# Four dummy products of TensorE ahead of the first rows instead of 22, and none in the router's chain

## The edit

The loop of dummy products at the start runs 4 times instead of 22. The helper `keep_warm` and its three calls between the router's logits and ranks are gone; each wrote a 128x256 product to a bank that was overwritten later. All else is as it was.

```diff
-WARM_UP = 22
+WARM_UP = 4
...
             pe.wait_ge(j_row, 1)
-            def keep_warm(n):
-
-                for _ in range(n):
-                    M.matmul(ps[0][:, 0:T], ident[:, :], bgu[:, 0:T], start=True, stop=True)
-
             logit_parts(1, 0)
-            keep_warm(1)
             pe.wait_ge(s_sel, 1)
             b = into(pe, "rank0")
             filled(M.matmul(b[:, 0:NE], prefix[:, :], sel[:, 0, :], start=True, stop=True), "rank0")
             turn_raw(3)
-            keep_warm(1)
             logit_parts(1, 1)
             logits(1)
 
-            keep_warm(1)
             job_biases()
             pe.wait_ge(s_sel, 2)
```

## The computation

```python
h = rms_norm(x, mix_norm[l])
proj = h @ w_in[l]
...
x = x + memory_cross_attention(...)          # ends with o @ w_xo
h = rms_norm(x, moe_norm[l])
logits = h @ w_router + b_router
top_val, top_idx = lax.top_k(logits, 4)
top_w = softmax(top_val)
for e in range(32):
    gu = h @ w_gate_up[e] + b_gate_up[e]
    gate = minimum(gu[:, :1024], 7.0); up = clip(gu[:, 1024:], -7.0, 7.0)
    act = (up + 1.0) * (gate * sigmoid(1.702 * gate))
    y = y + combine[:, e:e+1] * (act @ w_down[e] + b_down[e])
```

## The kernel as it stood

| what | value |
|---|---|
| time, median of 3 runs | 1284.18 us (1284.13 to 1284.59) |
| the profiled execution, its own time | 1283.76 us |
| its span | 1282.0 us |
| PE busy | 1216.9 us, 95% of the span |
| DMA over the span | 348 GB/s on the mean; 427 to 430 GB/s in most slices from 384 us on |
| chain that ended last | PE 62%, DMA 33% |
| granted clock of TensorE | 0.989 on the mean |
| first weight tile | issued at 1.73 us, landed 9.7 us later |

### One profiled run, no edit

How to read it: one execution, slowest core, us unless ns; L and a number is a source line. 1 busy time by engine, 2 the same in 40 slices (tenths; PEclk the granted TensorE clock), 3 DMA queues, 4 the chain that set the end, 5 groups by cost and what they waited for, 6 DMA issues and landing times.

```text
span 1282.0 us, 13854 instructions
## 1 busy us (share of the span) xinstructions
PE 1216.9 (95%) x5738; PEld 590.8 (46%) x5738; DVE 344.6 (27%) x669; ACT 158.1 (12%) x296; POOL 41.6 (3%) x73
## 2 busy tenths in 40 slices
PE   8999999999999999999999999999999999999998
PEld 7687796468444343343333334333433333343422
DVE  2647653402132213122130303020211203031202
ACT  3353321013111000010000000000100000000001
POOL 4100220000000000000000000000000000000000
PEclk9999999999999999999999999999999999999999
DMA  8634410282879999999999999999999999999996
GB/s 259 226 103 144 148 67 1 88 318 93 366 308 427 429 427 427 427 428 427 427 428 427 427 427 429 426 428 428 426 428 428 426 429 426 428 427 427 429 420 251
DMA packets 56955, 445.73 MB, mean 348 GB/s; under 512 B 12504, under 2 KB 12536, under 8 KB 31416
## 3 DMA queue, kind: packets, MB, share of 16 engines
q1 hardware_dynamic: 53848, 444.69, 83.9%
q10 hardware_dynamic: 3040, 0.08, 0.1%
HBM read 443.69 MB, written 1.07 MB: 347 GB/s over the span
## 4 chain that ended last, share of the span: by engine, by line
PE 62%; DMA 33%; SPq 2%; DVE 1%; issue 1%; ACT 1%; POOL 0%; DVEq 0%; POOLq 0%; ACTq 0%
DMA ring<-in_w_down_dram 21%; PE ps L2054 16%; PE ps L2009 12%; PE ps L1443 9%; DMA kvx<-in_w_down_dram 6%; PE ps L1948 4%; PE ps L1450 4%; DMA kvx<-in_w_gate_up_dram 3%; DMA work<-in_w_down_dram 3%; PE ps L1677 2%; PE ps L1750 2%; SPq L471 2%; PE ps L1955 1%; PE ps L1531 1%; PE ps L2019 1%
## 5 line engine op out<-in xcount | busy, mean ns | idle before, releaser
L2009 PE MATMUL ps<-ring,work 128*64 128x512 f32 x1248 | 282.1, 607 | 18.9 <-DMA ring<-in_w_gate_up_dram 18.8
L2009 PEld LDWEIGHTS ps<-ring,work 128*64 128x64 f32 x1248 | 92.2, 140 | 205.6 <-issue 195.6
L1360 DVE TENSOR_TENSOR xs<-xs,ps 128x512 f32<-128x512 f32 x64 | 44.0, 688 | 400.0 <-PE ps L1955 400.0
L2054 PE MATMUL ps<-ring,work 128*64 128x512 f32 x608 | 136.8, 596 | 6.7 <-DMA ring<-in_w_down_dram 5.0
L2009 PE MATMUL ps<-early,work 128*64 128x512 f32 x208 | 95.1, 611 | 8.0 <-DMA kvx<-in_w_gate_up_dram 7.9
L2009 PE MATMUL ps<-kvx,work 128*64 128x512 f32 x208 | 95.2, 612 | 0.0
L2009 PE MATMUL ps<-rowsT,work 128*64 128x512 f32 x192 | 86.4, 604 | 7.6 <-DMA work<-in_w_gate_up_dram 7.6
L909 ACT ACTIVATE work<-ps 128x512 f32<-128x512 f32 x32 | 19.1, 597 | 570.3 <-DVE ps L1373 570.3
L1443 PE MATMUL ps<-rowsT,ring 128*128 128x256 f32 x384 | 84.4, 380 | 3.2 <-DVE rowsT L977 3.2
L2009 PE MATMUL ps<-work 128*64 128x512 f32 x192 | 86.6, 604 | 0.0
L2054 PEld LDWEIGHTS ps<-ring,work 128*64 128x64 f32 x608 | 42.6, 137 | 81.2 <-issue 73.5
(11 more groups left out here) (314 smaller groups left out, 1209.3 us busy)
## 6 DMA issues: line engine op xcount, KB each, us to landing
ring<-in_w_gate_up_dram SPq DMA_DIRECT2D x78, 2048.0 KB, 36.1
ring<-in_w_down_dram SPq DMA_DIRECT2D x36, 2048.0 KB, 35.7
early<-in_w_gate_up_dram SPq DMA_DIRECT2D x12, 2048.0 KB, 35.2
kvx<-in_w_gate_up_dram SPq DMA_DIRECT2D x12, 2048.0 KB, 39.6
rowsT<-in_w_gate_up_dram SPq DMA_DIRECT2D x12, 2048.0 KB, 35.1
work<-in_w_gate_up_dram SPq DMA_DIRECT2D x12, 2048.0 KB, 39.5
ring<-in_w_in_dram SPq DMA_DIRECT2D x7, 2048.0 KB, 9.7
work<-in_w_down_dram SPq DMA_DIRECT2D x6, 2048.0 KB, 39.4
```

The costliest lines, as they stand in the source:

```text
L1360: V.tensor_tensor(dst, dst, ps[banks[tb]][:, :], ALU.add).then_inc(j_add, 1)
L2009: ins = M.matmul(ps[b][r, :], hgT[:, k, r], w[a][:, kk, WIDE * b:WIDE * b + WIDE], start=False, stop=(k == KD - 1))
L2054: ins = M.matmul(ps[4 + b][r, :], actT[:, k, r], w[a][:, kk, WIDE * b:WIDE * b + WIDE], start=False, stop=(k == KF - 1))
```

## Measured

The kernel needs nearly the same time, 0.19% more.

Over 20 executions of each kernel the changed one takes 1287.03 us at the median (1284.15 to 1288.6) and the one before 1284.2 us (1283.17 to 1285.11). The ratio is 1.0019, 95% interval 1.0013 to 1.0026: slower by about 2.5 us. The spread has grown from 1.9 us to 4.5 us. The 20 times of the changed kernel lie in groups, three at 1284.15 to 1284.34 us, seven at 1285.07 to 1286.56 and ten at 1287.49 to 1288.6. The execution profiled after took 1288.11 us (span 1286.1 us), one of the long ones; 2.5 us is the difference of the means, and this trace shows over 4. One execution of the kernel before, beside the first four experiments, took 1570.18 us at a mean granted clock of 0.753 and is left out of every mean as a slow run.

What follows compares the result with a forecast made beforehand. TensorE was taken to bound the start and most waits until the weight stream restarts near 370 us. The sum was 1284.2 + 1.1 (start) - 0.2 (router) = 1285.1 us, 8 times in 10 between 1283.0 and 1289.2.

Steps and rivals of the forecast that it cites:

- the case that was called the less likely one: Router: TensorE's clock drops without the products, about 3.5 us more, giving 1288.6 us; slower by over 0.2% had chance 0.32.
- the router's part of the sum: Router's stretch: leaving out the three products gains 0.2 us, entered as -0.2 us.
- The start: First projection: starts 0.8 us earlier with four dummies, loses 1.9 us at half pace, costing about 1.1 us.
- The transport to the end: From the weight stream's restart near 370 us: a shift at the start or in the router reaches the end almost whole.
- the term: Start of the kernel: four dummies instead of 22 cost about 1.1 us.
- The router's likeliest case: Router's stretch: only the first dummy stands before something awaited, the other two fill waits; a gain of 0.2 us.
- the other side: Ranks, gather and first expert products run partly at half pace: about 3.5 us more; slower by over 0.2% had chance 0.32.
- The 0.2 us of gain: Router: the first dummy, 0.70 us, precedes something awaited, but VectorE is busy for most of it; gain 0.2 us.

Runs made afterwards that it cites:

- the first four experiments: Each against the kernel before: four dummies alone, 1284.9 us; router's products left out alone, 1285.6 us; three products in one place, 1283.2 us; 14 dummies, 1283.5 us.

## Looking back

### Why the prediction held in its range, and which steps missed

The prediction was 1285.1 us with a range of 1283.0 to 1289.2, most likely within 0.2%. The median of 1287.03 us lies in it, and the ratio of 1.0019 is at the very edge of 0.2%. The likeliest value was 1.9 us too low. That the range held is owed to its width, which took in the case that was called the less likely one; the router's part of the sum had the wrong sign.

**Main cause.** The change lets TensorE's clock stand at half in two stretches whose time reaches the end whole, and by the means and the traces the larger is the router's. With the router's three products left out alone the kernel took 1285.6 us on the mean, 1.5 us above before; with the 22 dummies cut to four alone, 1284.9 and 1284.5 us in two comparisons, 0.8 and 0.35 us above. All three executions profiled without the router's products have the clock at 0.50 there, none of the three profiled with 22 or 4 dummies and the products at their old places has. With 14 dummies and the products at their old places it was at 0.50 for a shorter time, so the products make the fall rarer and don't prevent it. In the long executions the gather (16 records) takes 3.76 us in place of 2.02, and the first 32 records of the experts' products 8.02 in place of 7.02.

**The start: right, as one case of several.** Said was that the turns would run at the slow pace from 7.3 us on, the first projection would start near 12.2 us and lose 1.9 us to the slow pace, a cost of 1.1 us. The trace has 7.35 us, 12.02 us and 16.09 instead of 14.05 us, a cost of 1.02 us. That is one case of several: with four dummies the projection took between 14.05 us (full pace throughout) and 16.20 us and ended between 25.87 and 28.48 us in six profiled executions, with 22 it ended between 26.03 and 27.26 us in four. The means of these ends are 27.67 and 26.61 us, 1.06 us apart. The differences of the times, +0.35 and +0.8 us, are smaller than the term. In four of the six the projection waited at last for its first weights, which landed 9.95 to 10.42 us after they were issued, and not for VectorE's copies as was said. The Trainium skill (TensorE: Matmul & The Clock Gate, Part 1: The HAM clock gate) states that the array is at half its clock by default until activity releases it, and that the same kernel differs from run to run in how many products are slow. The traces agree: the same 22 dummies had a median of 421 ns in two executions and of 275 ns in two others.

**The transport to the end: right.** Said was that a shift ahead of the restart of the weight stream near 370 us reaches the end almost whole. From restart to stores it is 907.3 us before and after, with the restart at 369.74 and 373.78 us, and 906.9 to 907.3 us in ten of the eleven profiled executions.

**The router's likeliest case: wrong.** This is the step that failed. Said was that leaving out the products gains 0.2 us and that a fall of the clock is the other side, 3.5 us, behind a chance of 0.32. The fall came in all three profiled executions without the products, and with them alone left out the mean is +1.5 us, where the sum had -0.2. The size was near: 3.0 us in the long ones (28.92 against 25.92 us), about 1.4 to 1.6 us where the half rate was short. The trace before had a warning in it: TensorE busy 3.18 of 5 us in that stretch (355 to 360 us) with its clock still 1.00, of which 0.81 us were the router's dummies. Said was that without them about 1.9 us stay; that took off both later ones whole, though one began at 354.53 us and was done by 355.13 us. Measured without them are 2.54 us in the same stretch of the work, and the clock fell even so. That the two later products fill waits was true of the chain and missed what they do for the clock.

**The 0.2 us of gain: right, and outweighed.** Said was that only the first product stands before something awaited, mostly hidden behind VectorE. With the three products left out and 22 dummies the way from the first L1893 product to the gather took 16.59 us at full clock, before 16.85: a gain of 0.26 us. It isn't more since VectorE is then in its sum of the residual (L1188, 354.41 to 355.01 us in the changed kernel) and takes the positions only after it. Where the three products stood together ahead of the job's biases, the gain up to the restart was 0.07 us (25.85 instead of 25.92 us), as there they and the biases behind them end at 358.11 us, later than the second selection at 357.78 us, and hold up the second ranks.

**Left open.** The parts (0.35 or 0.8, and 1.5 us) give 1.9 to 2.3 us against 2.5 measured, which the intervals allow. But they don't add in general. Only long executions of the changed kernel were profiled, so what its shorter ones have is not shown; that they have a short fall or none is an estimate from the prices above. With the three products together ahead of the job's biases, 22 dummies gave 1283.2 us twice and four gave 1287.0 and 1285.7 us, with single executions up to 1290.93 us. One such trace shows the clock falling just as the three products start, which then take 2.54 us instead of 1.38 and delay the second ranks. But it lost only 0.45 us up to the restart, as its start was a good one, and 2.4 us behind it: 0.9 in the last experts' products, at half the clock for longer than elsewhere, and 1.5 in the landing of the last stores. How often either happens, and why it favours the 22, was not settled.

### What to carry to other kernels

A product whose result nobody reads can still be worth its time: before taking it out, look at how busy TensorE is in that stretch without it and what stands behind, and price those products at half the clock. Put such products where TensorE would wait anyway, and don't count on them: one that begins after the clock has fallen costs nearly double (2.54 us instead of 1.38) and may stand in the chain. And judge such a change by many executions, since one trace shows one case of the clock.

### What the runs showed that was not expected

In the first 10 us the granted clock column reads 1.00 in both kernels, while the dummies and turns at 421 and 418 ns are at the slow pace. Durations and spacing tell the start, the column doesn't.

The kernel before loses its clock too, in the experts' part, after waits for weights. One product with the wait before it, then windows of the kernel before (stretch, its length; busy of PE, PEld, DVE, ACT, POOL; PEclk, DMA share, GB/s):

```profile
659.58 1.09 PE L2009 MATMUL ps<-early,work 128*64 128x512 f32 x1 [2.42 <-DMA kvx<-in_w_gate_up_dram]
```

```profile
656.00:658.00 2.00, 1.16 (x6) 0.14 (x2) 0.00 (x0) 0.00 (x0) 0.00 (x0) 1.00 1.06 451
658.00:660.00 2.00, 0.42 (x2) 0.32 (x4) 0.00 (x0) 0.00 (x0) 0.00 (x0) 0.84 0.96 410
660.00:662.00 2.00, 2.00 (x6) 0.53 (x4) 0.00 (x0) 0.00 (x0) 0.00 (x0) 0.50 1.00 426
662.00:664.00 2.00, 2.00 (x10) 0.73 (x8) 0.00 (x0) 0.00 (x0) 0.00 (x0) 0.81 1.02 434
```

The transfers keep their 410 to 451 GB/s in these windows, and the time from restart to stores is 906.9 to 907.3 us in ten of the eleven profiled executions, all with several such drops, and 908.15 us in one. The Trainium skill (TensorE: Matmul & The Clock Gate, HAM oscillation) describes this pattern, a wait on a transfer after which the products start at half the clock; the rows agree, with a wait of 2.42 us and a clock of 0.50 behind it. They add that it is nearly free where the transfers set the pace. In the last experts' products, where the one execution of 908.15 us had it for longer, it was not.

And 22 dummies are more than the start needs: 14 were no worse (1283.5 against 1284.1 us, within the interval), and in the profiled execution the first projection started at 11.76 us, when its weights had landed, and at full pace.
